# Moving twelve of sixteen output-projection tiles of a hybrid encoder layer into its attention loop

## Chip, cores and metric

The kernel runs on all 8 NeuronCores of one Trainium2 chip, one program per core with no exchange between cores. Four batches of 4096 tokens are split in two, so that a core owns 2048 tokens. The metric is the device time of the slowest core in microseconds.

## The reference, cut to what matters

```python
z = rms_norm(h, mix_norm) @ w_in                 # q, k, v, xr, xg
y_attn = block_attention(q, k, v)                # 8 query heads, 2 key heads, width 64, 4096 keys
y_lru = bidirectional_rglru(conv(xr)) * gelu(xg)
y = concatenate([rms_norm(y_attn, attn_out_norm), rms_norm(y_lru, lru_out_norm)])
h = h + y @ w_out                                # the output projection
h = h + square(relu(rms_norm(h, mlp_norm) @ w_up)) @ w_down
h = h + sigmoid(rms_norm(h, ple_norm) @ w_gate) * (p @ w_proj)
out = rms_norm(h, final_norm)
```

The norms of the two halves of `y` divide a token's row by its root mean square. The kernel multiplies the raw halves with `w_out` and applies the two factors per token when it adds the products to `h`.

## The kernel before

Each core first projects all 4096 tokens of its batch (queries for its own 2048 only), then runs the recurrent group, then attention, then the output projection, the MLP, and the gated embedding with the final norm.

A small scheduler (`Sched`) records every operation in program order, and each engine then carries out its own operations strictly in that order. An operation waits, by a semaphore for each engine, for the last writer of each buffer that it reads and for the readers and writers of each buffer that it writes (`Sched.op`, `_needs_sync`, line 90). Buffers are tracked whole: a read of some columns of a tile waits for the tile's last writer in program order, whatever columns that one wrote. Helpers record the operations, so the profile's lines are theirs: L297 is every matmul, L301 every PE transpose, L311 every ScalarE activation, L314 tensor-tensor operations, L318 tensor-scalar, L325 scalar-tensor-tensor, L329 copies, L332 reciprocals, L345 DMA issues.

**Attention** (lines 752 to 844) is one loop over `NIT` = 512 iterations. Iteration n belongs to query block qb = n // 128 (512 queries), to the head pair g = (n // 32) % 4, and to key tile kt = n % 32 (128 keys). The two heads of a pair lie on partitions 0 to 63 and 64 to 127. PSUM has 8 banks of 512 f32 columns: banks 0 to 3 hold two pairs of score tiles (`sprs`), banks 4 to 7 two pairs of output accumulators (`uprs`), and the head pairs take the accumulator pairs in turn. An iteration issues, in this order:

- on PE the two score matmuls of iteration n + 1 (`qk`, 64 partitions each);
- on ScalarE one exponential over both score banks of iteration n, 128x1024;
- on PE the two value matmuls of iteration n into the accumulators (65 columns of weights, of which the last gives the softmax sum in partition 64);
- whatever `todo` holds for this iteration.

After the last key tile of a head pair `epi1` (line 788) takes the reciprocal of each of the two rows of sums on DVE, straight from PSUM, and has a DMA on SP's queue spread each over 64 partitions (`bcs`). Eight iterations later `epi2` (line 794) does three DVE operations for each head: the product of accumulator and `bcs`, its square into `ysq`, and its product with the norm's gain into `YA[hh]`. `YA[hh]` is one tile per head over all 2048 tokens, of which a query block fills a quarter. Fourteen iterations after a block's last pair `epi3` (line 804) sums the squares with 32 one-column matmuls into a score bank, and DVE copies 4 columns to `ssq_a`. After the last iteration the three run at once.

```python
if g == 3:
    d3 = n if last else n + 14
    todo.setdefault(d3, []).append(lambda bp, qb=qb: epi3(qb, bp))
```

**The output projection** (line 918) comes after the loop. For each of 16 token tiles (128 tokens) it issues 16 matmuls over 64 partitions (8 heads, two halves of 512 columns) into one bank pair and 8 over 128 partitions (the recurrent group, `YL`) into another, then on DVE two scalar-tensor-tensor operations that read the bank pair, scale it by the token's factor and add `H[i]`, and on ScalarE the squares of `H[i]`, summed into `ssq_m`. Four bank pairs go round. Both factors come from a Sqrt on ScalarE and a reciprocal on DVE just ahead of it (lines 876 to 879). The weights of the MLP's first quarter (`load_w(0)`, line 868) are put on POOL's queue where attention's buffers are released. `nt_pre` and `nt_post` then normalise and transpose `H` for the MLP.

Of the kernel before, what the change touches and what calls it, by code (L numbers as in the profile page):

```python
# [239 lines left out]
def build_program(stop_after="G", dumps=()):  # L240
# [29 lines left out]
    with ExitStack() as es:  # L270
# [480 lines left out]
        if stop_n >= STAGE["B"]:  # L751
            YA = [AR.alloc(f"YA{i}", TOK, BF16) for i in range(8)]
            ssq_a = AR.alloc("ssq_a", 32, F32)
            PT = [AR.alloc(f"PT{i}", 1024, BF16) for i in range(3)]
            rd = [AR.alloc(f"rd{i}", 512, F32) for i in range(2)]
            bcs = [AR.alloc(f"bcs{i}", 512, F32) for i in range(2)]
            y0 = [AR.alloc(f"y0{i}", 512, F32) for i in range(2)]
            ysq = AR.alloc("ysq", 8 * 512, BF16)
            if stop_n >= STAGE["G"]:
                WoA = AR.alloc("WoA", 8 * 1024, BF16)  # L760
                WoL = AR.alloc("WoL", 4 * 1024, BF16)
                dma("pool", WoA.v(0, [[1024, 8], [1, 1024]], np_=64),
                    w_out[0:512, :].rearrange("(h p) n -> p h n", p=64), "wo", [], [WoA])
# [24 lines left out]
            def epi1(up):  # L788
                for h2 in range(2):
                    recip(rd[h2].c(0, 512, p0=64, np_=1), PS(up[h2], 0, [[1, 512]], p0=64, np_=1), [PB[up[h2]]], [rd[h2]])  # L790
                    src = bass.AP(rd[h2].base.tensor, 64 * rd[h2].pstep + rd[h2].off, [[rd[h2].pstep, 1], [0, 64], [1, 512]])
                    dma("sp", bcs[h2].c(0, 512, np_=64), src, f"bc{h2}", [rd[h2]], [bcs[h2]])

            def epi2(qb, g, up, bp):
                for h2 in range(2):
                    hh = g * 2 + h2
                    tt("dve", y0[h2].c(0, 512, np_=64), PS(up[h2], 0, [[1, 512]], np_=64), bcs[h2].c(0, 512, np_=64),
                       ALU.mult, [PB[up[h2]], bcs[h2]], [y0[h2]])
                    tt("dve", ysq.c(hh * 512, (hh + 1) * 512, np_=64), y0[h2].c(0, 512, np_=64), y0[h2].c(0, 512, np_=64),
                       ALU.mult, [y0[h2]], [ysq])  # L800
                    ts("dve", YA[hh].c(qb * 512, (qb + 1) * 512, np_=64), y0[h2].c(0, 512, np_=64),
                       prm.c(P_AG + hh, P_AG + hh + 1, np_=64), ALU.mult, [y0[h2], prm], [YA[hh]])
# [12 lines left out]
            for n in range(NIT):
                qb, g, kt = n // 128, (n // 32) % 4, n % 32
                up = uprs[(n // 32) % 2]
                sp = sp_cur
                if n + 1 < NIT:
                    sp_cur = sprs[1] if sp is sprs[0] else sprs[0]  # L820
                    qk(n + 1, sp_cur)
                pt = PT[ptn[0] % 3]
                ptn[0] += 1
                act(pt.full(), PS(sp[0], 0, [[1, 1024]]), AF.Exp, [PB[sp[0]], PB[sp[1]], misc], [pt],
                    bias=misc.c(M_NB, M_NB + 1), scale=scale)
                vx = VX[kt // 4]
# [24 lines left out]
        if stop_n >= STAGE["G"]:  # L851
# [17 lines left out]
            junk2 = [AR.alloc(f"junk2_{i}", D, BF16) for i in range(2)]  # L869
            j2n = [0]  # L870
# [5 lines left out]
            act(ssq_a.c(16, 32), ssq_a.c(0, 16), AF.Sqrt, [ssq_a], [ssq_a], scale=1.0 / 512, bias=EPS)  # L876
            recip(ssq_a.c(16, 32), ssq_a.c(16, 32), [ssq_a], [ssq_a])
            act(ssq_l.c(16, 32), ssq_l.c(0, 16), AF.Sqrt, [ssq_l], [ssq_l], scale=1.0 / 512, bias=EPS)
            recip(ssq_l.c(16, 32), ssq_l.c(16, 32), [ssq_l], [ssq_l])
# [338 lines left out]
```

How the kernel before makes its waits and increments, by code:

```python
        def run(e, eng):  # L118
            waited = {}
            for o in streams[e]:
                need = {}
                for d, raw in o.deps.items():
                    if not self._needs_sync(o, d, raw):
                        continue
                    s = engsem[d.eng]
                    if need.get(s, (0,))[0] < d.sigval:
                        need[s] = (d.sigval, s)
                for k, v in o.dma_waits.items():
                    s = dmasem[k]
                    if need.get(s, (0,))[0] < v:
                        need[s] = (v, s)
                for s, (v, _) in need.items():
                    if waited.get(s, 0) < v:
                        eng.wait_ge(s, v)
                        waited[s] = v
                inst = o.fn(eng)
                if o.dma_key is not None:
                    inst.then_inc(dmasem[o.dma_key], 16)
                elif o.signal:
                    inst.then_inc(engsem[o.eng], 1)
            if e == "sp":
                for k in final_keys:
                    eng.wait_ge(dmasem[k], self.dma_count[k] * 16)
```

## Time and profile before

| what | value |
|---|---|
| median of 3 runs | 1921.04 us (1919.99 to 1922.33) |
| the profiled execution | 1921.14 us |
| its span, slowest core (7) | 1919.6 us |
| spans of the 8 cores | 1911.6 to 1919.6 us |
| busy share PE, DVE, ACT | 74%, 45%, 53% |
| chain that ended last | PE 48%, ACT 26%, DVE 12%, issue 9%, DMA 3% |

The span runs from the first to the last instruction, and the time of the execution is 1.5 us more. All times in the rows are from the start of the span on core 7, in us. The chain is the work that ended last, followed back from the last instruction to what released it. PE is TensorE's matmuls, PEld its weight loads, ACT is ScalarE, DVE is VectorE.

### The profile page before, as it was taken

Reading aid. Unit: us, or ns where it says so; the run is one execution under the profiler, and the core shown is the slowest. Engines: PE = TensorE matmul, PEld = TensorE weight load, DVE = VectorE, ACT = ScalarE, POOL = GpSimd, SP = SyncE. Lnnn points to the kernel's source line nnn. Section 1 sums busy time; section 2 is a strip of 40 time slices with the busy share of each in tenths; the row PEclk is TensorE's granted clock in tenths of the full one; section 3 lists DMA queues with packets and bytes.
Section 4 is the critical chain, followed back from the end, with each engine's and each line's share of the span. In section 5 each row is a group of like instructions: output and inputs, shape, how many; then the busy total and the mean of one; then the engine's idle time right before and its main releaser. Section 6 shows DMA issues by size and latency. Waiting matters only on the chain.

```text
span 1919.6 us, 20223 instructions; the slowest of 8 cores (1911.6 to 1919.6 us)
## 1 busy us (share of the span) xinstructions
PE 1429.1 (74%) x6816; PEld 564.6 (29%) x6816; DVE 867.4 (45%) x1102; ACT 1024.2 (53%) x1253; POOL 18.8 (1%) x47
## 2 busy tenths in 40 slices
PE   1588765535347777778777777978999999987744
PEld 1344432212112222222222212334444444443322
DVE  2677765786732322332232224455333333345444
ACT  3344555566569999998998981211111111234444
POOL 1000000000000000000000000000000000000000
PEclk9888887767679999999999997988999999988877
DMA  7322310000071221131122117050140222100111
GB/s 187 92 61 61 100 22 1 0 1 0 11 208 6 10 8 6 6 12 6 6 9 9 6 11 111 0 88 1 18 69 4 44 45 44 23 12 33 44 44 44
DMA packets 37877, 70.17 MB, mean 37 GB/s; under 512 B 12688, under 2 KB 14864, under 8 KB 37776
## 3 DMA queue, kind: packets, MB, share of 16 engines
q1 hardware_dynamic: 21808, 43.70, 12.8%
q0 software_dynamic: 15968, 25.17, 8.4%
q8 instruction: 57, 0.93, 0.2%
q14 instruction: 44, 0.36, 0.1%
HBM read 81.44 MB, written 8.39 MB: 47 GB/s over the span
## 4 chain that ended last, share of the span: by engine, by line
PE 48%; ACT 26%; DVE 12%; issue 9%; DMA 3%; DVEq 0%; ACTq 0%; POOL 0%; POOLq 0%; SPq 0%
PE ps L297 47%; ACT arena L311 24%; DVE arena L314 6%; DMA arena<-w_in 3%; DVE arena L325 3%; ACT L311 2%; DVE arena L318 2%; PE ps L301 1%; DVE arena L348 1%; DVE arena L332 0%; DVE arena L339 0%; DMA arena<-arena 0%; DVEq L134 0%; ACTq L134 0%; DVE arena L329 0%
## 5 line engine op out<-in xcount | busy, mean ns | idle before, releaser
L297 PE MATMUL ps<-arena 128*128 128x512 bf16 (+5 forms) x6176 | 1375.8, 381 | 373.4 <-ACT arena L311 179.5
L297 PEld LDWEIGHTS ps<-arena 128*128 128x128 bf16 (+2 forms) x6176 | 517.8, 101 | 1216.9 <-issue 827.8
L311 ACT ACTIVATE arena<-ps,arena 128x1024 bf16<-128x1024 f32 (+1 forms) x576 | 622.9, 1113 | 131.8 <-PE ps L297 115.0
L311 ACT ACTIVATE arena<-ps 128x512 f32<-128x512 f32 (+7 forms) x304 | 155.1, 538 | 403.3 <-PE ps L297 390.7
L311 ACT ACTIVATE arena<-arena 128x1024 bf16<-128x1024 f32 (+8 forms) x232 | 171.2, 745 | 255.6 <-DVE arena L325 118.9
L314 DVE TENSOR_TENSOR arena<-arena 128x512 bf16<-128x512 f32 (+7 forms) x378 | 233.5, 635 | 162.8 <-ACT arena L311 130.1
L332 DVE RECIPROCAL arena<-ps 1x512 f32<-1x512 f32 x32 | 105.1, 3320 | 350.7 <-PE ps L297 350.7
L314 DVE TENSOR_TENSOR arena<-ps,arena 128x1024 bf16<-128x1024 bf16 (+2 forms) x144 | 120.3, 835 | 126.9 <-DMA arena<-arena 99.1
L314 DVE TENSOR_TENSOR arena<-arena,ps 128x1024 f32<-128x1024 f32 (+1 forms) x67 | 78.4, 1173 | 129.1 <-PE ps L297 129.1
L301 PE MATMUL ps<-arena 128*128 128x128 bf16 x640 | 60.6, 254 | 95.5 <-DVE arena L318 89.1
L311 ACT ACT_TABLE_LOAD x61 | 78.3, 1283 | 99.9 <-PE ps L297 66.3
L325 DVE SCALAR_TENSOR_TENSOR arena<-arena 128x1024 f32<-128x1024 f32 x80 | 98.3, 1229 | 20.1 <-ACT arena L311 15.6
L318 DVE TENSOR_SCALAR arena<-arena 128x1024 bf16<-128x1024 f32 (+3 forms) x150 | 81.4, 547 | 22.3 <-ACT arena L311 11.1
L301 PEld LDWEIGHTS ps<-arena 128*128 128x128 bf16 x640 | 47.8, 113 | 115.9 <-issue 111.7
L325 DVE SCALAR_TENSOR_TENSOR arena<-ps,arena 128x1024 f32<-128x1024 f32 x32 | 41.1, 1284 | 48.5 <-PE ps L297 48.5
L348 DVE TENSOR_TENSOR_SCAN arena<-arena 128x1024 f32<-128x1024 f32 x24 | 55.9, 2331 | 2.5
L332 DVE RECIPROCAL arena<-arena 128x1 f32<-128x1 f32 (+3 forms) x90 | 15.4, 172 | 69.9 <-ACT arena L311 69.9
L325 DVE SCALAR_TENSOR_TENSOR arena<-arena,ps 128x1024 f32<-128x1024 f32 x16 | 19.5, 1221 | 44.2 <-ACT arena L311 35.0
L329 DVE CAST arena<-arena 128x1024 bf16<-128x1024 f32 (+2 forms) x18 | 11.4, 635 | 45.1 <-ACT arena L311 45.0
L339 DVE TENSOR_REDUCE arena<-arena 128x2 f32<-128x128 f32 (+1 forms) x48 | 20.0, 416 | 21.8 <-ACT arena L311 20.1
L311 ACT ACTIVATION_READ_ACCUMULATOR arena<-arena 128x1 f32 x80 | 15.4, 192 | 0.0
L345 POOL DMA_DIRECT2D arena<-w_up x4 | 3.5, 876 | 899.6 <-PE ps L297 899.6
(16 smaller groups left out, 21.2 us busy)
## 6 DMA issues: line engine op xcount, KB each, us to landing
arena<-x_own SPq DMA_DIRECT2D x32, 512.0 KB, 11.0
arena<-x_oth SPq DMA_DIRECT2D x16, 512.0 KB, 3.7
arena<-w_up POOLq DMA_DIRECT2D x4, 2048.0 KB, 17.4
arena<-w_down POOLq DMA_DIRECT2D x4, 2048.0 KB, 22.4
out<-arena SPq DMA_DIRECT2D x16, 512.0 KB, 2.6
arena<-arena SPq DMA_DIRECT2D x32, 128.0 KB, 7.8
arena<-w_in SPq DMA_DIRECT2D x8, 384.0 KB, 4.5
arena<-w_in POOLq DMA_DIRECT2D x8, 256.0 KB, 6.2
```

The lines of the kernel that those rows point to most:

```text
L297: S.op("pe", lambda e: e.matmul(out, lhsT=lhsT, rhs=rhs, start=start, stop=stop), bufs(rd), bufs(wr))
L301: S.op("pe", lambda e: e.transpose(out=out, in_=in_, identity=ident), bufs(rd), bufs(wr))
L311: S.op("act", lambda e: e.activation(out=out, in_=in_, func=func, **kw), bufs(rd), bufs(wr))
L314: S.op(eng, lambda e: e.tensor_tensor(out=out, in0=in0, in1=in1, op=op), bufs(rd), bufs(wr))
L318: S.op(eng, lambda e: e.tensor_scalar(out=out, in0=in0, scalar1=s1, scalar2=None, op0=op0), bufs(rd), bufs(wr))
L325: S.op("dve", lambda e: e.scalar_tensor_tensor(out=out, in0=in0, scalar=scalar, in1=in1, op0=op0, op1=op1), bufs(rd), bufs(wr))
L329: S.op(eng, lambda e: e.tensor_copy(out=out, in_=in_), bufs(rd), bufs(wr))
L332: S.op("dve", lambda e: e.reciprocal(out=out, in_=in_), bufs(rd), bufs(wr))
L339: S.op("dve", lambda e: e.tensor_reduce(out=out, in_=in_, axis=axis, op=op), bufs(rd), bufs(wr))
L345: S.op(q, lambda e: e.dma_start(out=out, in_=in_), bufs(rd), bufs(wr), dma_key=key)
L348: S.op("dve", lambda e: e.tensor_tensor_scan(out=out, data0=d0, data1=d1, initial=init, op0=ALU.mult, op1=ALU.add), bufs(rd), bufs(wr))
```

## The change

PSUM is divided anew: all head pairs accumulate in banks 4 and 5 (`UP`), and banks 6 and 7 (`DP`) belong to the output projection. So that the next pair can use banks 4 and 5, `epi1` first copies both accumulators with their row of sums to SBUF (`UC`, two sets in turn), and reciprocal, product and square work there. During query blocks 1 to 3 the output projection of the block before is laid out by iteration number (`dsched`): a token tile takes 28 iterations, with one matmul after the value matmuls in 24 of them, and DVE's scalar-tensor-tensor after the 16th and 24th. Each block's factors get a Sqrt and a reciprocal of their own at its 16th iteration (`d_rstd_a`); those of the recurrent group come before the loop. The squares of the 12 tiles go from ScalarE to DVE. Four tiles stay after the loop.

```diff
-            rd = [AR.alloc(f"rd{i}", 512, F32) for i in range(2)]
-            y0 = [AR.alloc(f"y0{i}", 512, F32) for i in range(2)]
+            UC = [[AR.alloc(f"UC{p}{h}", 512, F32) for h in range(2)] for p in range(2)]
...
+                act(ssq_l.c(16, 32), ssq_l.c(0, 16), AF.Sqrt, [ssq_l], [ssq_l], scale=1.0 / 512, bias=EPS)
+                recip(ssq_l.c(16, 32), ssq_l.c(16, 32), [ssq_l], [ssq_l])
...
-            uprs = [(4, 5), (6, 7)]
+            UP = (4, 5)
+            DP = (6, 7)
...
+            def epi1(par):
                 for h2 in range(2):
-                    recip(rd[h2].c(0, 512, p0=64, np_=1), PS(up[h2], 0, [[1, 512]], p0=64, np_=1), [PB[up[h2]]], [rd[h2]])
...
+                    uc = UC[par][h2]
+                    cp("dve", uc.c(0, 512, np_=65), PS(UP[h2], 0, [[1, 512]], np_=65), [PB[UP[h2]]], [uc])
+                for h2 in range(2):
+                    uc = UC[par][h2]
+                    recip(uc.c(0, 512, p0=64, np_=1), uc.c(0, 512, p0=64, np_=1), [uc], [uc])
+                    src = bass.AP(uc.base.tensor, 64 * uc.pstep + uc.off, [[uc.pstep, 1], [0, 64], [1, 512]])
+                    dma("sp", bcs[h2].c(0, 512, np_=64), src, f"bc{h2}", [uc], [bcs[h2]])
...
+            def d_attn(i, half, hh):
+                mm(PS(DP[half], 0, [[1, 512]]), YA[hh].c(i * 128, (i + 1) * 128, np_=64),
+                   WoA.c(hh * 1024 + half * 512, hh * 1024 + half * 512 + 512, np_=64), hh == 0, hh == 7,
+                   [YA[hh], WoA], [PB[DP[half]]])
...
+            def d_stt(i, ssq_t):
+                stt(H[i].full(), PS(DP[0], 0, [[1, 1024]]), ssq_t.c(16 + i, 17 + i), H[i].full(), ALU.mult, ALU.add,
+                    [PB[DP[0]], PB[DP[1]], ssq_t, H[i]], [H[i]])
...
+            def d_rstd_a(qb_):
+                c0 = qb_ * 4
+                act(ssq_a.c(16 + c0, 20 + c0), ssq_a.c(c0, c0 + 4), AF.Sqrt, [ssq_a], [ssq_a], scale=1.0 / 512, bias=EPS)
+                recip(ssq_a.c(16 + c0, 20 + c0), ssq_a.c(16 + c0, 20 + c0), [ssq_a], [ssq_a])
...
+                for qb_ in range(1, 4):
+                    at(qb_ * 128 + 15, lambda qb_=qb_: d_rstd_a(qb_ - 1))
+                    for j in range(4):
+                        i = (qb_ - 1) * 4 + j
+                        base = qb_ * 128 + 16 + 28 * j
+                        for k in range(8):
+                            at(base + k, lambda i=i, k=k: d_attn(i, 0, k))
+                            at(base + 8 + k, lambda i=i, k=k: d_attn(i, 1, k))
+                        at(base + 16, lambda i=i: d_stt(i, ssq_a))
+                        for k in range(4):
+                            at(base + 17 + k, lambda i=i, k=k: d_lru(i, 0, k))
+                            at(base + 21 + k, lambda i=i, k=k: d_lru(i, 1, k))
+                        at(base + 25, lambda i=i: (d_stt(i, ssq_l), d_ssq_dve(i)))
...
                 for f_ in todo.pop(n, []):
                     f_(sp)
+                for f_ in dsched.pop(n, []):
+                    f_()
                 if kt == 31:
-                    epi1(up)
+                    epi1(par)
...
-            for i in range(16):
+            for i in range(12, 16):
                 pa = next_pair()
```

`d_lru` is the like of `d_attn` for the 8 matmuls of the recurrent group over 128 partitions, and `d_ssq_dve` squares `H[i]` with a summing scalar-tensor-tensor.

## Rows read from the trace of the kernel before

**Rows 1.** Busy time by stage: us, then PE, PEld, DVE, ACT, POOL; PEclk, DMA share, GB/s.

```profile
595.00:707.00 112.00, 88.80 (x390) 23.11 (x388) 30.29 (x24) 106.44 (x98) 0.00 (x0) 1.00 0.23 8
```

**Rows 2.** The chain that ended last, in attention: start, us, what.

```profile
642.21 0.14 issue
642.34 0.96 PE ps L297 x4
...
643.38 1.12 ACT arena L311
```

**Rows 3.** Timeline, same stretch: start, us, engine, line, operation, [idle before, releaser].

```profile
642.34 1.92 PE L297 MATMUL ps<-arena 128*65 128x512 bf16 x8 [0.38 <-ACT arena L311]
642.86 0.10 PEld L297 LDWEIGHTS ps<-arena 64*128 64x128 bf16 x2 [0.41 <-issue]
```

**Rows 4.** Timeline of the output projection on DVE: first operation of tiles 1 and 15.

```profile
1179.39 1.28 DVE L325 SCALAR_TENSOR_TENSOR arena<-ps,arena 128x1024 f32<-128x1024 f32 x1 [2.19 <-PE ps L297]
...
1254.85 1.28 DVE L325 SCALAR_TENSOR_TENSOR arena<-ps,arena 128x1024 f32<-128x1024 f32 x1 [2.20 <-PE ps L297]
```

**Rows 5.** The chain that ended last, in the MLP.

```profile
1313.10 387.69 PE ps L297 x1792
```

**Rows 6.** Timeline at the end of the first head pair.

```profile
586.87 0.91 PE L297 MATMUL ps<-arena 128*65 128x512 bf16 x4 [0.38 <-ACT arena L311]
587.35 6.57 DVE L332 RECIPROCAL arena<-ps 1x512 f32<-1x512 f32 x2 [40.39 <-PE ps L297]
...
597.80 0.68 DVE L314 TENSOR_TENSOR arena<-ps,arena 64x512 f32<-64x512 f32 x1 [3.89 <-DMA arena<-arena]
...
599.20 0.47 DVE L318 TENSOR_SCALAR arena<-arena 64x512 bf16<-64x512 f32 x1
...
601.96 0.68 DVE L314 TENSOR_TENSOR arena<-ps,arena 64x512 f32<-64x512 f32 x1 [2.28 <-DMA arena<-arena]
```

**Rows 7.** Groups by form, whole span: busy us, mean ns of one, idle before.

```profile
L332 DVE RECIPROCAL arena<-ps 1x512 f32<-1x512 f32 x32 | 105.1, 3320 | 350.7 <-PE ps L297 350.7
...
L314 DVE TENSOR_TENSOR arena<-ps,arena 64x512 f32<-64x512 f32 x32 | 21.9, 683 | 99.1 <-DMA arena<-arena 99.1
L318 DVE TENSOR_SCALAR arena<-arena 64x512 bf16<-64x512 f32 x32 | 15.1, 472 | 0.0
...
L332 DVE RECIPROCAL arena<-arena 128x1 f32<-128x1 f32 x48 | 7.6, 157 | 51.6 <-ACT arena L311 51.6
...
L332 DVE RECIPROCAL arena<-arena 128x10 f32<-128x10 f32 x16 | 3.5, 216 | 6.5 <-ACT arena L311 6.5
...
L311 ACT ACTIVATE arena<-arena 128x4 f32<-128x4 f32 x8 | 1.6, 199 | 19.2 <-DVE arena L318 19.1
```

**Rows 8.** Timeline of ScalarE in the recurrent group, around a change of table.

```profile
502.56 1.11 ACT L311 ACTIVATE arena<-ps,arena 128x1024 f32<-128x1024 f32 x1 [3.21 <-PE ps L297]
503.70 1.28 ACT L311 ACT_TABLE_LOAD   x1
...
504.99 2.00 ACT L311 ACTIVATE arena<-arena 128x1024 f32<-128x1024 f32 x2
```

**Rows 9.** Timeline of ScalarE around the sum of squares of block 0.

```profile
712.66 2.12 ACT L311 ACTIVATE arena<-ps,arena 128x1024 bf16<-128x1024 f32 x2 [0.18 <-PE ps L297]
716.31 2.12 ACT L311 ACTIVATE arena<-ps,arena 128x1024 bf16<-128x1024 f32 x2 [1.53 <-PE ps L297]
719.27 1.11 ACT L311 ACTIVATE arena<-ps,arena 128x1024 bf16<-128x1024 f32 x1 [0.84 <-PE ps L297]
720.81 2.12 ACT L311 ACTIVATE arena<-ps,arena 128x1024 bf16<-128x1024 f32 x2 [0.42 <-PE ps L297]
```

**Rows 10.** Issue and first use of the MLP's weights; queue, KB each, us to landing.

```profile
1147.12 0.88 POOL L345 DMA_DIRECT2D arena<-w_up  x1 [615.56 <-PE ps L297]
...
1274.47 15.33 PE L297 MATMUL ps<-arena 128*128 128x512 bf16 x64
...
arena<-w_down POOLq DMA_DIRECT2D x4, 2048.0 KB, 22.4
```

More of the change, by code:

```diff
@@ L768, in build_program @@
                     dma("sp", H[i].full(), x_own[i * 128:(i + 1) * 128, :], f"hx{i // 4}", [], [H[i]])
+                ssq_m = AR.alloc("ssq_m", 48, F32)
+                junk2 = [AR.alloc(f"junk2_{i}", D, BF16) for i in range(2)]
+                j2n = [0]
+                act(ssq_l.c(16, 32), ssq_l.c(0, 16), AF.Sqrt, [ssq_l], [ssq_l], scale=1.0 / 512, bias=EPS)
+                recip(ssq_l.c(16, 32), ssq_l.c(16, 32), [ssq_l], [ssq_l])
             sprs = [(0, 1), (2, 3)]
             spn = [0]
-            uprs = [(4, 5), (6, 7)]
+            UP = (4, 5)
+            DP = (6, 7)
             ptn = [0]
@@ L786, in qk, with epi2 @@
                        QT[qb].c(g * 512, (g + 1) * 512, p0=64 * h2, np_=64), True, True, [kT, QT[qb]], [PB[sp[h2]]])
-            def epi1(up):
+            def epi1(par):
                 for h2 in range(2):
-                    recip(rd[h2].c(0, 512, p0=64, np_=1), PS(up[h2], 0, [[1, 512]], p0=64, np_=1), [PB[up[h2]]], [rd[h2]])
-                    src = bass.AP(rd[h2].base.tensor, 64 * rd[h2].pstep + rd[h2].off, [[rd[h2].pstep, 1], [0, 64], [1, 512]])
-                    dma("sp", bcs[h2].c(0, 512, np_=64), src, f"bc{h2}", [rd[h2]], [bcs[h2]])
-            def epi2(qb, g, up, bp):
+                    uc = UC[par][h2]
[5 more added lines that the diff above has]
+                    dma("sp", bcs[h2].c(0, 512, np_=64), src, f"bc{h2}", [uc], [bcs[h2]])
+            def epi2(qb, g, par, bp):
                 for h2 in range(2):
                     hh = g * 2 + h2
[L797 to L802, printed above, removed]
+                    uc = UC[par][h2]
+                    tt("dve", uc.c(0, 512, np_=64), uc.c(0, 512, np_=64), bcs[h2].c(0, 512, np_=64),
+                       ALU.mult, [uc, bcs[h2]], [uc])
+                    tt("dve", ysq.c(hh * 512, (hh + 1) * 512, np_=64), uc.c(0, 512, np_=64), uc.c(0, 512, np_=64),
+                       ALU.mult, [uc], [ysq])
+                    ts("dve", YA[hh].c(qb * 512, (qb + 1) * 512, np_=64), uc.c(0, 512, np_=64),
+                       prm.c(P_AG + hh, P_AG + hh + 1, np_=64), ALU.mult, [uc, prm], [YA[hh]])
             def epi3(qb, bp):
@@ L809, in epi3, with d_lru @@
                 cp("dve", ssq_a.c(qb * 4, qb * 4 + 4), PS(bp[0], 0, [[1, 4]]), [PB[bp[0]]], [ssq_a])
+            def d_attn(i, half, hh):
+                mm(PS(DP[half], 0, [[1, 512]]), YA[hh].c(i * 128, (i + 1) * 128, np_=64),
+                   WoA.c(hh * 1024 + half * 512, hh * 1024 + half * 512 + 512, np_=64), hh == 0, hh == 7,
+                   [YA[hh], WoA], [PB[DP[half]]])
+            def d_lru(i, half, cc):
+                mm(PS(DP[half], 0, [[1, 512]]), YL[cc].c(i * 128, (i + 1) * 128),
+                   WoL.c(cc * 1024 + half * 512, cc * 1024 + half * 512 + 512), cc == 0, cc == 3,
+                   [YL[cc], WoL], [PB[DP[half]]])
@@ new lines, in d_stt, with d_ssq_dve @@
+            def d_stt(i, ssq_t):
+                stt(H[i].full(), PS(DP[0], 0, [[1, 1024]]), ssq_t.c(16 + i, 17 + i), H[i].full(), ALU.mult, ALU.add,
+                    [PB[DP[0]], PB[DP[1]], ssq_t, H[i]], [H[i]])
+            def d_ssq_dve(i):
+                jk = junk2[j2n[0] % 2]
+                j2n[0] += 1
+                S.op("dve", lambda e: e.scalar_tensor_tensor(out=jk.full(), in0=H[i].full(), scalar=1.0, in1=H[i].full(),
+                                                             op0=ALU.mult, op1=ALU.mult, accum_out=ssq_m.c(i, i + 1)),
+                     bufs([H[i]]), bufs([jk, ssq_m]))
@@ L816, in build_program @@
                 qb, g, kt = n // 128, (n // 32) % 4, n % 32
-                up = uprs[(n // 32) % 2]
+                par = (n // 32) % 2
                 sp = sp_cur
@@ L828, in build_program @@
                 for h2 in range(2):
-                    mm(PS(up[h2], 0, [[1, 512]], np_=65), vx.c(vo + 65 * h2, vo + 65 * h2 + 65),
-                       pt.c(512 * h2, 512 * h2 + 512), kt == 0, kt == 31, [vx, pt], [PB[up[h2]]])
+                    mm(PS(UP[h2], 0, [[1, 512]], np_=65), vx.c(vo + 65 * h2, vo + 65 * h2 + 65),
+                       pt.c(512 * h2, 512 * h2 + 512), kt == 0, kt == 31, [vx, pt], [PB[UP[h2]]])
                 for f_ in todo.pop(n, []):
                     f_(sp)
+                for f_ in dsched.pop(n, []):
+                    f_()
                 if kt == 31:
-                    epi1(up)
+                    epi1(par)
                     last = (n + 1 >= NIT)
                     d2 = n if last else n + 8
-                    todo.setdefault(d2, []).append(lambda bp, qb=qb, g=g, up=up: epi2(qb, g, up, bp))
+                    todo.setdefault(d2, []).append(lambda bp, qb=qb, g=g, par=par: epi2(qb, g, par, bp))
                     if g == 3:
@@ L843, in build_program @@
                             f_(sp)
-            assert not todo
-            AR.release(*PT, *rd, *bcs, *y0, ysq, *QT, *KT, *VX)
+            assert not todo and not dsched
+            AR.release(*PT, *bcs, *UC[0], *UC[1], ysq, *QT, *KT, *VX)
             if stop_n == STAGE["B"]:
@@ L855, in next_bank @@
                 return next_pair()[0]
-            ssq_m = AR.alloc("ssq_m", 48, F32)
             WU = [AR.alloc(f"WU{i}", 8 * 1024, BF16) for i in range(1)]
@@ L868, in build_program @@
             load_w(0)
-            junk2 = [AR.alloc(f"junk2_{i}", D, BF16) for i in range(2)]
-            j2n = [0]
             def sq_accum(src, dst_t, col):
@@ L875, in sq_accum @@
                 act(jk.full(), src.full(), AF.Square, [src], [jk, dst_t], accum=dst_t.c(col, col + 1))
[L876 to L879, printed above, removed]
+            d_rstd_a(3)
             HN = []
```

4 lines of the change are left out of this document (added).

## The prediction

> **What bounds it.** The table of stages is read first: in attention no engine is full. In 112 us ScalarE is busy for 106.4 in 98 records (pairs of them overlap a little) and PE for 88.8 [rows 1]. So the chain of waits decides, and there the reader sees a ring: value and score matmuls 0.96 us, an exponential 1.12, 0.14 until PE starts again [rows 2]. It closes in 2.30 us (0.96, 0.08 of hand-over up to 643.38, 1.12, 0.14). Exponential n releases value matmuls n; behind them on PE stand the score matmuls that exponential n + 2 waits for. Two such rings run interleaved, so an iteration costs 1.15 us. PE's four matmuls lie inside the ring, though PE idles 0.38 us in it [rows 3]: whatever is put between value and score matmuls lengthens the ring. The output projection after the loop is bounded by PE; a tile takes (1254.85 - 1179.39) / 14 = 5.39 us [rows 4].
>
> **Removed.** 12 tiles x 5.39 = **-64.7 us**. Their ScalarE squares lay beside PE, and DVE has room for them.
>
> **Matmuls in the loop.** 12 x 24 = 288 iterations get one more 512-column matmul, issued after the value and before the score matmuls. One in a stream costs 387.69 / 1792 = 0.216 us [rows 5]. It is in the ring, and a ring is two iterations: +0.108 each, x 288 = **+31.1 us**. An iteration goes from 1.15 to 1.26. Below: nothing, if it fitted into PE's idle time; the ring speaks against it. Above: going from 128-partition value matmuls to 64-partition score matmuls takes 0.52 us from the first value matmul to the score weights' load [rows 3], more than 2 x 0.216 by 0.09. The new matmul has the form of one neighbour, so it adds no further change of form; if each did, +0.045 x 288 = 13 us more. I take 31.1, as the ring gives it.
>
> **One accumulator pair.** Let t = 0 be the start of a head pair's last value matmuls. DVE sees the first bank at 0.48 [rows 6]. Two copies follow that the trace does not show; the nearest rows are 0.68 (PSUM source) and 0.47 (SBUF only) [rows 7], and I take 0.65, near the first because the source is PSUM. They end at 1.85. The second value matmul of the next pair would start at about 1.4 and starts at 1.9: 0.5 us of ring, at 15 ends of pairs, **+7.5 us** (2 with 0.47, 9 with 0.68). At the very end the copies stand on the path: **+1.3**.
>
> **The factors.** d_rstd_a puts a Sqrt between exponentials in three blocks. A change of table is 1.28 us, and exponential, load and next activation follow each other at 502.56, 503.70 and 504.99 with no gap [rows 8]. Two loads and an activation of four columns (0.2 [rows 7]) make 2.8: x 3 = **+8.4 us**. The Trainium skill ("ScalarE: Activation LUTs", What ACT_TABLE_LOAD costs) puts a drain of about 1.38 us on top of each load; by it the sum would be 8.3 us longer. The Sqrt of the recurrent group runs before the loop while ScalarE waits for PE: nothing, and 0.3 if that cover is gone. epi3 gets its squares 1.3 us later, of which 0.5 is hidden behind the later value matmuls: between 0 and 0.8, I take 0.5, **+1.5** for three.
>
> **What is queued behind the reciprocals.** Each engine works in order, so everything behind epi1 on DVE waits for two reciprocals, 6.57 us [rows 6]. They move from PSUM to SBUF, which no row of this size shows; but small ones in SBUF take (216 - 157) / 9 = 6.6 ns an element and this one 3320 / 512 = 6.5 [rows 7], so I keep 3.29 each. They end at t = 8.45. The product for head 0 starts 7.1 us after its reciprocal in rows 6 (597.80 against 590.6) and for head 1 8.0 (601.96 against 593.9), because of the broadcast DMAs on SP's queue; a head's three operations take 1.87 (597.80 to 599.67). So YA of head 0 is written at 5.15 + 7.1 + 1.87 = 14.1 and of head 1 at 8.45 + 8.0 + 1.87 = 18.3. PE has score matmuls behind each projection matmul, hence a late one stops the ring. In each of blocks 1 to 3:
> - Iteration 32: the first scalar-tensor-tensor of tile 0 stands directly behind the reciprocals. It reads banks 6 and 7 from 8.5 to 9.8. The matmul of iteration 33 writes them and would run at about 3.1; it runs at 9.9. Stall 6.8.
> - Iteration 60: no reciprocal ahead, and iteration 60 has no matmul of its own. Nothing.
> - Iteration 69, behind the pair end at 63: done at 9.8, and next needed at 72, which is about 12. Nothing. But the matmul of iteration 75 reads YA[3], whose last writer in program order is epi2 of iteration 71, though it wrote other tokens. It would run at 15.8 and gets the tile at 18.4. Stall 2.6.
> - Iteration 97, behind the pair end at 95: done at 9.8, needed at 100, about 7.0. Stall 2.9. Then iteration 105 reads YA[5], written at 18.4; it would now run at 16.2. Stall 2.2 more.
>
> That is 14.5 us; some 0.2 of each is slack between the two rings, so 13.8, x 3 = **+41.4 us**. With faster broadcasts (7.1 for both) it is 0.9 less at each YA stall, 5 in all; if the two YA waits were not there, 14 less.
>
> **The clock.** After the sum of squares PE comes back at a lower granted clock, and the exponentials then stand 1.54 apart [rows 9]. From 712.66 to 720.81 there are 5 exponentials in 8.15 us instead of 5.75: 1.35 of the loss is the gap itself (1.53 idle against 0.18), 1.05 the slow stretch behind it. Four new gaps of a block are as long or longer (the Sqrt, 33, 75, 100 with 105): 4 x 1.1 x 3 = **+13.2 us**. Between 0 and double, as in the changed loop an iteration has a matmul more to slow down.
>
> **Hidden.** The MLP's first weights are issued at 1147.12 and first used at 1274.47 [rows 10]; with the stage 64.7 shorter there are still 62 us between, against 22.4 from issue to landing for the slower of the two loads [rows 10]. Cost nothing.
>
> **Sum.** -64.7 + 31.1 + 7.5 + 1.3 + 8.4 + 1.5 + 41.4 + 13.2 = +39.7. The profiled execution took 1921.1, as good as the median of 1921.0: **1961 us**, slower by 2.1%. About 0.2% (4 us) can be told from no change.
>
> **Rivals.**
> *The reciprocals in SBUF are fast* (the faster side). Were a 1x512 reciprocal in SBUF as quick as other DVE operations there, 0.47 us [rows 7], the pair would end at 2.9, the first operation at 4.2, iteration 33 would lose 1.2, and no YA write would be late. Then: -64.7 + 31.1 + 7.5 + 8.4 + 3.6 for the stalls, 3.3 for the clock after the Sqrt alone, and -4.4 at the end of attention, where copies (1.3) and quick reciprocals (-5.7) are on the path. That is -15, **1906**. For: no row shows this size in SBUF. Against: 6.6 ns an element. 0.10.
> *They take half*, 1.66 us. They end at 5.2, the first operation at 6.5; iteration 33 loses 3.4, the YA tiles come at 15.1 and are not late. -64.7 + 31.1 + 7.5 + 8.4 + 10.2 + 6.6 - 2.0 = -2.9, **1918**. This is where the sign turns: above 1.7 us the change costs time. The same slope in the small rows speaks against it. The Trainium skill would have it so ("VectorE: DVE Perf Modes", What auto-detection actually checks): one source and the destination both in SBUF allow two elements per cycle. By that rule the small reciprocals too would be quick; the trace does not agree (6.6 ns an element against 6.5). 0.04.
> *The projection matmul fits into PE's idle time.* All else stays: 1961 - 31 = **1930**. For: 0.38 us idle [rows 3]; against: that idle time comes before the value matmuls, not where the new one stands. 0.08.
> *The clock stays low in the loop*: the new gaps follow each other, and a slow iteration is 1.54 against 1.15 even without the new matmul. If a third of the 384 iterations ran so, 128 x 0.39 = 50 us take the place of the 13: **1998**. For: four gaps a block; against: rows 9 show the clock back after two iterations. 0.06.
>
> **From this to the numbers.** The forecast has 0.72: its own range, with copies at 0.47, no clock loss and quicker broadcasts (-5.5, -13, -5), is 1937, and with a shape change per matmul and twice the clock loss (+13, +13) 1987. The range of 1926 to 1992 takes in the hidden matmul. Faster: 0.10 and the larger part of the 0.04, 0.12; same 0.04; slower 0.84.
>
> **What would show it.** The after profile should have exponentials 1.26 us apart where a projection matmul stands between; an idle PE of some 6 us behind DVE L325 just after each first pair of blocks 1 to 3; PE waiting for L318 some 18 us after the second and third pair ends; reciprocals of 3.3 us from arena; 6 more table loads; 12 tiles fewer after the loop. I am wrong if the reciprocals are under 1.7 us, if the spacing stays at 1.15, or if PE is not held behind DVE.

## The result, and the profile after

The changed kernel takes **1964.74 us** (median of 10 runs, 1963.07 to 2059.59) against 1921.14 for the kernel before in as many; the ratio is 1.0228 [1.0217, 1.0240], so it is slower by 43.6 us. The profiled execution took 1964.57 us, its slowest core (2) 1963.0. 1961 was forecast. Ranges and medians, here and below, are of all runs, of which some were disturbed and took longer; the ratios and their intervals are of the undisturbed ones.

Two stretches hold all of it. From the first to the last exponential of attention: 598.0 us before (core 7), 705.6 after (core 2; 701.8 on cores 1, 3, 5 and 7), **+107.6**. From there to the end of the span: 772.9 before, 709.6 after, **-63.3**. By query block the loop took 148.8, 150.1, 150.1, 149.0 before and 150.1, 184.7, 185.3, 185.6 after: block 0, which has no projection in it, is nearly as it was.

What engines waited for in the whole span shows a new kind of wait. The kernel before, then the changed one; the columns are engine and line <- releaser: us in total, times, longest:

```profile
PE ps L297 <- DVE arena L318: 16.1, 1, 16.1
...
PE ps L297 <- DVE arena L329: 12.1, 11, 1.6
```

```profile
PE ps L297 <- DVE arena L325: 29.6, 6, 7.2
PE ps L297 <- DVE arena L318: 26.7, 6, 16.1
PE ps L297 <- DVE arena L329: 19.1, 36, 1.6
```

PE never waited for L325 in attention before; now it does six times, for 29.6 us, and five times more for L318 (26.7 - 16.1 = 10.6; the one of 16.1 is in both).

The ring, in block 1 where every iteration has a projection matmul (chain of waits, as [rows 2]):

```profile
739.79 1.12 ACT arena L311
740.91 0.14 issue
741.05 1.18 PE ps L297 x5
...
742.31 1.12 ACT arena L311
```

Between an exponential and the next but one there are now five matmuls in 1.18 us where four took 0.96 [rows 2]. The ring closes in 742.31 - 739.79 = 2.52 instead of 2.30: 1.26 us an iteration, as forecast.

The first head pair's end in block 1 (timeline, as [rows 6]):

```profile
744.05 1.28 DVE L329 COPY arena<-ps 65x512 f32<-65x512 f32 x2 [23.08 <-PE ps L297]
...
744.88 0.38 PE L297 MATMUL ps<-arena 128*65 128x512 bf16 x1 [0.19 <-DVE arena L329]
745.36 6.56 DVE L332 RECIPROCAL arena<-arena 1x512 f32<-1x512 f32 x2
...
748.84 3.67 SPq L345 DMA_DIRECT2D arena<-arena  x2
751.95 1.28 DVE L325 SCALAR_TENSOR_TENSOR arena<-ps,arena 128x1024 f32<-128x1024 f32 x1
...
753.90 5.32 PE L297 MATMUL ps<-arena 64*128 64x512 bf16 x17 [7.17 <-DVE arena L325]
...
754.64 1.11 ACT L311 ACTIVATE arena<-ps,arena 128x1024 bf16<-128x1024 f32 x1 [7.22 <-PE ps L297]
...
756.60 1.11 ACT L311 ACTIVATE arena<-ps,arena 128x1024 bf16<-128x1024 f32 x1 [0.84 <-PE ps L297]
```

What matters here is the order on DVE: copies, both reciprocals, and only then the operation that frees banks 6 and 7. PE stands still for 7.17 us and ScalarE with it. This comes three times, once a block. The other three waits of a block, in the same view (ends of pairs 2 and 3):

```profile
808.26 1.47 DVE L314 TENSOR_TENSOR arena<-arena 64x512 f32<-64x512 f32 x2 [2.37 <-DMA arena<-arena]
...
810.28 1.68 PE L297 MATMUL ps<-arena 64*128 64x512 bf16 x8 [2.46 <-DVE arena L318]
...
845.89 5.34 PE L297 MATMUL ps<-arena 64*128 64x512 bf16 x18 [2.71 <-DVE arena L325]
...
854.49 1.67 PE L297 MATMUL ps<-arena 64*128 64x512 bf16 x8 [1.28 <-DVE arena L318]
```

The factors of block 0 (timeline of ScalarE and DVE, as [rows 8] and [rows 9]):

```profile
717.99 1.11 ACT L311 ACTIVATE arena<-ps,arena 128x1024 bf16<-128x1024 f32 x1 [2.22 <-PE ps L297]
...
719.13 1.28 ACT L311 ACT_TABLE_LOAD   x1
...
720.42 0.20 ACT L311 ACTIVATE arena<-arena 128x4 f32<-128x4 f32 x1
720.64 1.28 ACT L311 ACT_TABLE_LOAD   x1
...
721.94 2.12 ACT L311 ACTIVATE arena<-ps,arena 128x1024 bf16<-128x1024 f32 x2
```

Exponentials stand 721.94 - 717.99 = 3.95 us apart; 1.15 is usual, so this costs 2.8. Groups by form (as [rows 7]):

```profile
L332 DVE RECIPROCAL arena<-arena 1x512 f32<-1x512 f32 x32 | 104.9, 3315 | 0.5
...
L311 ACT ACT_TABLE_LOAD x67 | 86.0, 1283 | 85.4 <-PE ps L297 50.1 <-DVE arena L329 19.8 <-DMA arena<-gqk 8.5
...
L329 DVE COPY arena<-ps 65x512 f32<-65x512 f32 x32 | 20.6, 682 | 203.5 <-PE ps L297 203.5
```

The clock, in stretches of block 1: before a gap, in it, behind it and after that, then behind the gap at 845 (us, then PE, PEld, DVE, ACT, POOL busy; PEclk, DMA share, GB/s):

```profile
739.00:743.00 4.00, 3.70 (x19) 0.86 (x18) 0.00 (x0) 3.37 (x4) 0.00 (x0) 1.00 0.00 0
744.00:753.90 9.90, 2.32 (x10) 0.67 (x11) 9.12 (x5) 2.74 (x3) 0.00 (x0) 0.84 0.38 12
753.90:759.50 5.60, 5.32 (x17) 1.33 (x18) 1.76 (x3) 3.47 (x4) 0.00 (x0) 0.67 0.78 25
759.50:765.00 5.50, 4.89 (x22) 1.45 (x22) 2.72 (x4) 4.88 (x5) 0.00 (x0) 1.00 0.00 0
845.90:850.50 4.60, 4.60 (x15) 0.85 (x15) 2.95 (x5) 2.46 (x3) 0.00 (x0) 0.63 0.90 27
```

Behind a stretch in which PE was mostly idle it comes back at a granted clock of 0.63 to 0.67 on average, so for much of it at 1.2 GHz, and is then without a pause the bound (4.60 busy of 4.60). The first exponentials stand 1.95 us apart there (754.64 and 756.60 above) instead of 1.26. Over the whole loop the mean granted clock is 0.93, where it was 0.99 before.

The end of attention. The MLP's weights leave later than before [rows 10], and PE waits for the last head's product, which comes through copies, reciprocals and broadcast:

```profile
1253.85 0.88 POOL L345 DMA_DIRECT2D arena<-w_up  x1 [723.13 <-PE ps L297]
...
1271.33 1.47 DVE L314 TENSOR_TENSOR arena<-arena 64x512 f32<-64x512 f32 x2 [1.93 <-DMA arena<-arena]
...
1272.94 3.57 PE L297 MATMUL ps<-arena 64*128 64x1 bf16 x38 [17.69 <-DVE arena L314]
```

### The profile page after: what moved, and what is told of

Read it like the earlier page. It is cut to its first block, busy times and chain, and to the rows that moved or that the text cites. A ratio compares the mean times of both kernels' runs of the same rounds, so it can differ in the third digit from the quotient of the medians.

```text
span 1963.0 us, 20223 instructions; the slowest of 8 cores (1955.5 to 1963.0 us)
## 1 busy us (share of the span) xinstructions
PE 1442.2 (73%) x6722; PEld 553.7 (28%) x6816; DVE 903.2 (46%) x1161; ACT 1021.6 (52%) x1238; POOL 18.8 (1%) x47
## 4 chain that ended last, share of the span: by engine, by line
PE 48%; ACT 18%; DVE 15%; issue 12%; DMA 6%; DVEq 0%; ACTq 0%; POOL 0%; SPq 0%; POOLq 0%
PE ps L297 46%; ACT arena L311 15%; DVE arena L314 6%; DMA arena<-arena 4%; DVE arena L325 3%; ACT L311 3%; DMA arena<-w_in 3%; DVE arena L332 2%; DVE arena L318 2%; PE ps L301 1%; DVE arena L329 1%; DVE arena L348 0%; DVEq L134 0%; DVE arena L339 0%; ACTq L134 0%
## 5 line engine op out<-in xcount | busy, mean ns | idle before, releaser
L297 PE MATMUL ps<-arena 128*128 128x512 bf16 (+4 forms) x6082 | 1387.5, 387 | 403.8 <-ACT arena L311 158.0
L297 PEld LDWEIGHTS ps<-arena 128*128 128x128 bf16 (+2 forms) x6176 | 506.0, 101 | 1270.5 <-issue 904.1
L314 DVE TENSOR_TENSOR arena<-arena 128x512 bf16<-128x512 f32 (+9 forms) x410 | 255.3, 639 | 239.8 <-ACT arena L311 130.7
L311 ACT ACTIVATE arena<-arena 128x1024 bf16<-128x1024 f32 (+8 forms) x223 | 159.3, 721 | 220.5 <-DVE arena L325 68.3
L332 DVE RECIPROCAL arena<-arena 128x1 f32<-128x1 f32 (+4 forms) x125 | 120.9, 977 | 81.2 <-ACT arena L311 80.7
L325 DVE SCALAR_TENSOR_TENSOR arena<-ps,arena 128x1024 f32<-128x1024 f32 x32 | 41.1, 1283 | 211.1 <-PE ps L297 210.8
L329 DVE COPY arena<-ps 65x512 f32<-65x512 f32 (+3 forms) x53 | 25.7, 514 | 208.1 <-PE ps L297 206.7
L314 DVE TENSOR_TENSOR arena<-ps,arena 128x1024 bf16<-128x1024 bf16 (+2 forms) x112 | 98.4, 879 | 29.4 <-PE ps L301 24.3
L325 DVE SCALAR_TENSOR_TENSOR arena<-arena 128x1024 f32<-128x1024 f32 x80 | 98.3, 1229 | 20.1 <-ACT arena L311 15.5
L318 DVE TENSOR_SCALAR arena<-arena 128x1024 bf16<-128x1024 f32 (+3 forms) x150 | 81.4, 547 | 22.8 <-ACT arena L311 11.5
L325 DVE SCALAR_TENSOR_TENSOR arena<-arena,ps 128x1024 f32<-128x1024 f32 x16 | 19.5, 1221 | 43.8 <-ACT arena L311 34.7
L838 DVE SCALAR_TENSOR_TENSOR arena<-arena 128x1024 bf16<-128x1024 f32 x12 | 14.7, 1226 | 1.3
L311 ACT ACTIVATION_READ_ACCUMULATOR arena<-arena 128x1 f32 x68 | 13.2, 194 | 0.0
## 6 DMA issues: line engine op xcount, KB each, us to landing
arena<-x_own SPq DMA_DIRECT2D x32, 512.0 KB, 10.6
```

What stands on the lines that cost most here:

```text
L297: S.op("pe", lambda e: e.matmul(out, lhsT=lhsT, rhs=rhs, start=start, stop=stop), bufs(rd), bufs(wr))
L311: S.op("act", lambda e: e.activation(out=out, in_=in_, func=func, **kw), bufs(rd), bufs(wr))
L314: S.op(eng, lambda e: e.tensor_tensor(out=out, in0=in0, in1=in1, op=op), bufs(rd), bufs(wr))
L318: S.op(eng, lambda e: e.tensor_scalar(out=out, in0=in0, scalar1=s1, scalar2=None, op0=op0), bufs(rd), bufs(wr))
L325: S.op("dve", lambda e: e.scalar_tensor_tensor(out=out, in0=in0, scalar=scalar, in1=in1, op0=op0, op1=op1), bufs(rd), bufs(wr))
L329: S.op(eng, lambda e: e.tensor_copy(out=out, in_=in_), bufs(rd), bufs(wr))
```

## Experiments

The theory: the loop grew because a matmul in the ring costs 0.108 us, because four DVE results a block come late (two behind reciprocals in DVE's queue, two behind the broadcasts, on tiles whose old part alone is read), because of the Sqrts, and because the clock falls behind each gap. The rivals of the prediction stand against it, and a hidden price of the bank division.

"Loop" is from first to last exponential; all 512 are in the records of every core (701.8 to 705.6 us in the changed kernel; before, 596.3 on core 1 and 598.0 on the others). Ratios are to the kernel before, run on the same chip beside it. It ran anew beside e1 to e4, beside e5 to e8, and beside e9 and e10, so runs of different groups are compared by ratio and by loop.

### e1: the banks and copies alone

```diff
-                for qb_ in range(1, 4):
+                for qb_ in range(0):
...
-            d_rstd_a(3)
+            for q_ in range(4):
+                d_rstd_a(q_)
...
-            for i in range(12, 16):
+            for i in range(16):
```

> The changed kernel with all 16 projection tiles back behind the loop: one accumulator pair, copies to SBUF and reciprocals there, nothing else. Theory (the copies delay the second value matmul at each pair's end by 0.5 us in the ring, and stand on the path at the very end): 7.5 + 1.3 more than before, 1930 us. Rival (the copies are hidden, since the trace of before has PE idle between iterations): 1921 to 1923 us.

Measured: 1940.41 us, ratio 1.0079 [1.0052, 1.0106]; the total misses the expected 1930. The loop took 607.3 to 607.4 us on six cores, +9.3 to +11.0, where the theory has 9.0 in it (7.5 and 1.5). On cores 2 and 3 it took 613.8: their granted clock was 0.81 from 943 to 1101. The whole grew by more, 15 us by the ratio. That rest lies behind the loop, which took 772.9 to 774.7 us before and takes 774.6 (core 5) to 787.8 (core 0) here. Of the edit only the copies and the factors taken block by block stand there; the differences between cores go with the granted clock. Around and behind the wait at the end of attention it was 0.50 for 24 us on cores 2, 3 and 5, as in the kernel before, and they take 774.6 to 774.9. It was 0.50 for 27 us on cores 4 and 6 (777.7 and 777.8) and for 37 us on core 7 (781.4). Cores 0 and 1 had stretches at 0.81 after 1763 besides (787.8 and 781.1). What made the low clock last longer stays open. The rival of a hidden price in the bank division falls: 9 to 11 us of 107.6.

### e2: one YA tile for each head and query block

```diff
-            YA = [AR.alloc(f"YA{i}", TOK, BF16) for i in range(8)]
+            YA = [[AR.alloc(f"YA{i}_{q}", 512, BF16) for q in range(4)] for i in range(8)]
```

with every use indexed by head and block.

> The changed kernel with each head's YA kept as four tiles, one per query block, so that a projection matmul waits only for the block that it reads. Theory (the waits at iterations 75 and 105 are for a write of other tokens): both gaps vanish, 3.7 us a block and the slow stretch behind each, 12 to 20 us in three blocks, 1945 to 1953 us; the gaps at 33 and 100 stay. Rival (what is late there is the reciprocals' queue on DVE as such): the next DVE result is as late, no change, 1963 to 1967 us.

Measured: 1952.08 us (1951.45 to 1952.92), ratio 1.0137 [1.0114, 1.0159]; loop 688.4 to 690.2, so 11.6 to 17.2 shorter. Both are as expected. PE's waits:

```profile
PE ps L297 <- DVE arena L325: 28.1, 6, 6.7
...
PE ps L297 <- DVE arena L318: 16.1, 1, 16.1
```

The five waits for L318 are gone, the six for L325 stand. The two waits on YA were false: the matmul read tokens written a block earlier, and waited since the tile is tracked whole. 10.6 us of what went were PE's idle time; the rest is put down to the slow clock behind the waits.

### e3: the projection matmul ahead of the value matmuls

```diff
+                for f_ in dpre.pop(n, []):
+                    f_()
                 vx = VX[kt // 4]
```

where `dpre` takes the matmuls out of `dsched`: they are issued after the score matmuls of iteration n + 1, where PE would wait for the exponential.

> The changed kernel with the projection matmul issued behind the score matmuls and ahead of the value matmuls, where PE waits for ScalarE, and nothing else moved. Theory (the matmul costs only because it stands inside the ring of exponential, value matmuls, score matmuls): the ring is back at 2.30 us per two iterations, 25 to 31 us less, 1934 to 1940 us, exponentials 1.15 us apart. Rival (PE has no room: changes of form and the matmul fill it anyway): 1.22 to 1.26 us apart, 1955 to 1965 us.

Measured: 1952.43 us, ratio 1.0135 [1.0107, 1.0164]; the total was missed, the spacing was not. The chain in the stretch where every iteration has a projection matmul:

```profile
735.03 2.21 PE ps L297 x10
737.24 0.09 issue
737.33 2.21 PE ps L297 x10
```

Ten matmuls, two iterations with five each, in 2.30 us: 1.15 an iteration, though there is as much work as in the changed kernel. So the 0.108 was the price of the place in the ring. PE is now the chain itself, full but for 0.09. Yet of 31.1 us only 14 to 16 came back (the loop is 689.6 where it was 705.6, and 687.5 where it was 701.8). The waits say why:

```profile
PE ps L297 <- DVE arena L325: 34.5, 6, 7.6
PE ps L297 <- DVE arena L318: 30.4, 9, 16.1
```

40.2 us on late results have become 48.8. A matmul that comes sooner waits longer for a result whose time DVE and the DMAs set, and the mean granted clock of the loop is 0.92 where it was 0.93 (core 6 of e3, core 2 of the changed kernel).

### e4: the tiles laid on the head pairs

```diff
-                        base = qb_ * 128 + 16 + 28 * j
+                        base = qb_ * 128 + 32 * j
+                        for k in range(4):
+                            at(base + k, lambda i=i, k=k: d_lru(i, 0, k))
+                            at(base + 4 + k, lambda i=i, k=k: d_lru(i, 1, k))
+                        at(base + 8, lambda i=i: d_stt(i, ssq_l))
                         for k in range(8):
...
+                            hh = (2 * j + k) % 8
+                            at(base + 9 + k, lambda i=i, k=k, hh=hh: d_attn(i, 0, hh, k))
+                            at(base + 17 + k, lambda i=i, k=k, hh=hh: d_attn(i, 1, hh, k))
+                        at(base + 25, lambda i=i: (d_stt(i, ssq_a), d_ssq_dve(i)))
...
-                    d2 = n if last else n + 8
+                    d2 = n if last else n + 10
```

A tile's two operations now fall 8 and 25 iterations behind a pair's end, never next to the reciprocals, and the heads that the last pair writes come last.

> The changed kernel with the token tiles laid out on the 32 iterations of a head pair: recurrent-group matmuls at 0 to 7, their scalar-tensor-tensor at 8, attention matmuls at 9 to 24 with the newest heads last, scalar-tensor-tensor and square at 25, product of accumulator and broadcast at 9 instead of 7. Theory (PE stalls because single DVE results stand behind two reciprocals): the four gaps a block vanish, 41 us of stalls and some 10 of slow clock, 1910 to 1918 us, faster than before. Rival (DVE is too full in the loop, or the clock stays low for another reason): stalls turn up elsewhere, over 1940 us.

Measured: 1909.51 us, ratio 0.9912 [0.9885, 0.9940]: the expectation holds, and the change is now a gain. Loop 645.5, 56 to 60 shorter. PE's waits hold no line for L325, and for L318 only that of before:

```profile
PE ps L297 <- DVE arena L329: 20.1, 36, 1.6
PE ps L297 <- DVE arena L318: 16.2, 1, 16.2
```

The loop is 645.5 - 607.3 = 38.2 us longer than that of e1, against 31.1 + 8.4 = 39.5 for ring and factors. So all but these two and the banks was late DVE results and what followed from them. On core 2 PE's idle time for them was 40.2 and 60.1 went, on core 5 37.1 and 56.3: 19 to 20 us are the slow iterations behind the gaps and what else they shift. The mean granted clock of the loop is 0.98, as in e1.

### e5: the reciprocals made short

```diff
-                    recip(uc.c(0, 512, p0=64, np_=1), uc.c(0, 512, p0=64, np_=1), [uc], [uc])
+                    ts("dve", uc.c(0, 512, p0=64, np_=1), uc.c(0, 512, p0=64, np_=1), 0.001, ALU.mult, [uc], [uc])
```

> The changed kernel with each of the two 1x512 reciprocals replaced by a product with a constant of the same shape in place (the division by the softmax sums is left out), to see what their 3.3 us are worth. Theory (everything behind epi1 on DVE waits for them): the prediction's own price for quick reciprocals, 1906 us (1898 to 1914), no gap of PE behind DVE at 75, 100 and 105 and about 1 us left at 33. Rival (the broadcast DMAs decide, which take 7 to 8 us either way): the gaps at 75 and 105 stay, and half of the one at 33, over 1935 us.

Measured: 1920.55 us (10 runs, 1917.14 to 1990.67), ratio 0.9974 [0.9949, 0.9999]; loop 658.4 to 660.9. The expected 1906 was missed. The reciprocals do carry 41 to 47 us of the loop. The gap at 33 is down to 0.9 us (three waits for L325, 2.6 us in all), as expected, and those at 75 and 100 are gone; but that at 105 stays. End of pair 3 in block 1 (timeline):

```profile
825.82 0.76 DVE L318 TENSOR_SCALAR arena<-arena 1x512 f32<-1x512 f32 x2
...
826.37 1.09 SPq L345 DMA_DIRECT2D arena<-arena  x2
...
833.33 1.47 DVE L314 TENSOR_TENSOR arena<-arena 64x512 f32<-64x512 f32 x2 [4.06 <-DMA arena<-arena]
...
837.48 1.47 DVE L314 TENSOR_TENSOR arena<-arena 64x512 f32<-64x512 f32 x2 [2.28 <-DMA arena<-arena]
...
839.49 5.34 PE L297 MATMUL ps<-arena 64*128 64x512 bf16 x18 [2.25 <-DVE arena L318]
```

Both broadcasts are issued within 1.09 us, yet the second head's product starts 4.15 us after the first's. They land one after the other (833.24 and 837.38). With reciprocals of 3.3 us the spacing was 808.26 - 804.02 = 4.24, so the pause between the reciprocals had been hidden behind the first broadcast. At the end of attention it is the same: products at 1218.85 and 1222.77.

### e6: the factors by Ln and Exp

```diff
-                act(ssq_a.c(16 + c0, 20 + c0), ssq_a.c(c0, c0 + 4), AF.Sqrt, [ssq_a], [ssq_a], scale=1.0 / 512, bias=EPS)
-                recip(ssq_a.c(16 + c0, 20 + c0), ssq_a.c(16 + c0, 20 + c0), [ssq_a], [ssq_a])
+                act(ssq_a.c(16 + c0, 20 + c0), ssq_a.c(c0, c0 + 4), AF.Ln, [ssq_a], [ssq_a], scale=1.0 / 512, bias=EPS)
+                act(ssq_a.c(16 + c0, 20 + c0), ssq_a.c(16 + c0, 20 + c0), AF.Exp, [ssq_a], [ssq_a], scale=-0.5)
```

> The changed kernel with the attention factors taken as exp(-0.5 ln(s / 512 + eps)) on ScalarE, in place of Sqrt and a reciprocal. Theory (what the factors cost is the change of table between exponentials, twice in each of three blocks): if Ln and Exp share a table, six loads fewer, 8 us and the slow stretch behind, 1949 to 1956 us. Rival (the gap is the wait for the sum of squares, whatever the function): the gap at iteration 15 stays at 3.9 us, 1963 to 1966 us.

Measured: 1960.07 us, ratio 1.0181 [1.0152, 1.0211]; a gain of 4.7 us by the medians, 9 by the ratios, whose intervals are up to 6 us to either side; the loop is 3.1 to 8.5 us shorter (697.1 to 698.7). The total misses the expected 1949 to 1956, so less was gained than expected. The step itself did what it should (timeline; the groups count 61 table loads where there were 67):

```profile
718.14 1.11 ACT L311 ACTIVATE arena<-ps,arena 128x1024 bf16<-128x1024 f32 x1 [2.21 <-PE ps L297]
719.16 0.49 ACT L311 ACTIVATE arena<-arena 128x4 f32<-128x4 f32 x2
719.70 1.11 ACT L311 ACTIVATE arena<-ps,arena 128x1024 bf16<-128x1024 f32 x1
```

The exponentials are 1.56 apart, not 3.95. That is 2.4 us in each of three blocks, 7.2 with nothing else changed. As in e3, part of a gain can go into the waits and slow iterations behind it.

### e7 to e9: the parts together

e7 is e4 with the matmuls of e3; e8 adds e6.

> The aligned layout together with the projection matmul ahead of the value matmuls. Theory (in e3 the ring gave back 31 us and the fixed times of DVE's results took 19 of them again; aligned, nothing waits for those): 1909.5 less 31, 1876 to 1883 us. Rival (at 1.15 us an iteration the results behind the reciprocals are late again): gaps of PE behind DVE at 9, 15 or 16 of each group of 32, 1890 to 1905 us.

Measured: 1883.77 us, ratio 0.9786 [0.9759, 0.9812]; loop 616.5 to 618.9. That is a microsecond above the expected range, and PE again never waits for L325. With no late result, taking the matmuls out of the ring gives 27 to 29 us of loop, not 14 to 16.

> Aligned, matmul ahead, and factors by Ln and Exp. Theory (the terms are independent once no DVE result is late): 8 to 12 us less than e7, 1866 to 1874 us. Rival (Ln and Exp do not share a table with the loop's exponential): as e7 or slower.

Measured: 1872.80 us in the profiled execution; the three others took 1888.50, 1952.37 and 1955.76, which gives no interval, so the same kernel ran again.

> The kernel of e8 once more, since most of its timed runs were disturbed and it has no interval. Theory: 1872 to 1874 us, 10 to 12 us under e7. Rival (one lucky run): 1884 us, as e7.

Measured: 1872.89 us, ratio 0.9734 [0.9712, 0.9757]; loop 606.8 to 609.8, 7.7 to 11.9 less than in e7 core by core and 10 in the mean: here the factors give their full price of 8.4 and some of the slow iterations behind them. On cores 1, 3 and 5 the part behind the loop grew by 1.7 us (712.8 against 711.1). There the trace has a table load of 1.28 us in the chain at 1204.31 (core 1), behind the squares of the last tile and ahead of the MLP's norm; in e7 the one load (1188.21) comes before the last block's factors, beside PE's work, and the chain has none at that place.

### e10: the tail too

On top of e9, the recurrent part of the last four tiles goes into block 0's idle PE time, and while the last broadcasts are awaited PE multiplies heads 0 to 5 of tiles 12 to 14 into free banks:

```diff
+                for i, n0 in ((12, 73), (13, 82), (14, 105), (15, 114)):
+                    for k in range(4):
+                        at_mm(n0 + k, lambda i=i, k=k: d_lru(i, 0, k))
+                        at_mm(n0 + 4 + k, lambda i=i, k=k: d_lru(i, 1, k))
+                    at(n0 + 8, lambda i=i: d_stt(i, ssq_l))
...
+                        for i_ in (12, 13, 14):
+                            d_part(i_, LP[i_], range(6))
```

> As e8, with the recurrent-group part of the last four token tiles in the second half of block 0, with heads 0 to 5 of tiles 12 to 14 multiplied into free banks while PE waits for the last broadcasts, and with the last block's factor by Sqrt again. Theory (PE is idle for 18 us there and projection matmuls before that wait cost nothing): of the 27 us from the first to the last operation of the remaining projection some 11 are left, 1853 to 1859 us. Rival (PE comes back at the low clock and the early matmuls hold up the ring of block 0): 1862 to 1870 us.

Measured: **1855.48 us** (1853.83 to 1917.65), ratio 0.9643 [0.9624, 0.9663], as expected and the fastest. From the last exponential to the end it takes 697.6 us against 712.6 in e9. PE's wait there was 17.71 in e9 and is 9.92 here, with 38 matmuls ahead of it (timeline), two of attention and 36 of the three tiles:

```profile
1157.69 8.46 PE L297 MATMUL ps<-arena 128*65 128x512 bf16 x38 [0.49 <-ACT arena L311]
...
1176.08 9.55 PE L297 MATMUL ps<-arena 64*128 64x1 bf16 x52 [9.92 <-DVE arena L314]
```

## Why the prediction was right, step by step

The sign, the mechanism and 43.4 us (profiled executions) against a sum of 39.7 agree. The loop's terms made 103.1, measured 107.6; what lies behind it made -64.7 + 1.3 = -63.4, measured -63.3.

- **Matmuls in the loop**, +31.1: the spacing of 1.26 stands in the chain, and e3 shows that it is the place: 1.15 with the same matmuls elsewhere. The rival that they fit into PE's idle time was right about the room and wrong about where they stood.
- **One accumulator pair**, +7.5: a copy took 0.68, but two in a row 1.28 (744.05), as good as the 1.30 taken. At the pairs' ends of block 0 the exponentials are 1.69 apart, 0.54 more than usual, where 0.5 was taken. With epi3 it made 9.0; e1's loop shows 9.3 to 11.0.
- **The factors**, +8.4: 2.8 in each of three blocks, as the spacing of 3.95 shows; e9 gives back 10 us of loop. The Trainium skill ("ScalarE: Activation LUTs", What ACT_TABLE_LOAD costs) has a drain of about 1.38 us on top of each load; the trace does not agree, as the activations start at 720.42 and 721.94, 0.01 to 0.02 us after loads of 1.28.
- **The queue behind the reciprocals**: iteration 33 lost 7.17 us of PE's time (6.8 forecast), iteration 75 2.46 (2.6), iteration 100 2.71 (2.9). Iteration 105 lost 1.28, where 2.2 was forecast: PE came late to it by itself, as the iterations behind 100 ran at the low clock. The reciprocals took 3315 ns in SBUF, 3320 from PSUM. The rivals of a fast or halved reciprocal fall with this. By the Trainium skill ("VectorE: DVE Perf Modes", What auto-detection actually checks) one source and the destination in SBUF run at two elements per cycle, where firmware enables that for the operation. For the reciprocal the trace shows no such gain: 3315 against 3320 ns.
- **The clock**, +13.2: the mis-sized term. The loop's remainder after the other terms and PE's measured idle of 40.2 (41.4 forecast) is 107.6 - 31.1 - 7.5 - 8.4 - 1.5 - 40.2 = 18.9. That is a remainder and takes the errors of the other terms with it, but e4 gives 19 to 20 by another way. The allowance was taken from iterations at 1.54 against 1.15 [rows 9]. With one more matmul, at half the clock PE needs 1.95, which is 0.69 above 1.26 each, and one to four such iterations follow a gap. The rival of a clock that stays low was wrong by more: behind the gap at 753.90 it is back at 1.00 within 6 us, and the loss is not 50.
- **The hidden weights**: issued at 1253.85, first MLP matmul at 1318.43, 64.6 us between as against 22.4 to landing. Nothing, as forecast.
- **The rival's price, not the forecast's.** The quick reciprocal was put at 1906. By e5's ratio it is 0.9974 x 1921.1 = 1916. Its sum, like that of the halved reciprocal, leaves out the 1.5 of epi3, which is too little to explain this. The step that failed gave each head's product 7.1 to 8.0 us from its own reciprocal, as if broadcasts ran side by side. They follow each other by about 4 us. So the reciprocal's length from which the change costs time is below the 1.7 us of the prediction: with 0.38 us (825.82, two in 0.76) the change is barely ahead.

Left open: what sets the number of slow iterations behind a gap (one to four, differing by core and block), and whether broadcasts split otherwise would land together; neither was tried.

## What to carry to other kernels

Work put into a loop bounded by a ring of engines costs by where it stands in the issue order: the same 288 matmuls cost 0.108 us each between value and score matmuls, and almost nothing at the point where PE waits anyway (27 to 29 of 31 us came back in e7). List what each borrowed buffer waits for on in-order queues and on tiles tracked whole, and lay the new work away from the long operations; here that alone turned +2.3% into -0.9%. While a result still comes at a fixed late time, a quicker loop ahead of it pays only in part (14 to 16 of 31 us in e3), so the late results are to be taken away first.

## What the runs showed of the hardware

- Behind a wait of PE the granted clock was low (0.67 over 5.6 us behind one of 7.17, 0.63 over 4.6 us behind one of 2.71), and iterations took 1.95 instead of 1.26 us, one to four in a row. The waits of 37.1 to 40.2 us went with 19 to 20 us more.
- In e1 the granted clock was 0.81 on cores 2 and 3 over 158 us of the loop (943 to 1101); their loop took 613.8 us, that of the other cores 607.3 to 607.4.
- Two broadcasts of one partition over 64 (128 KB each), issued 0.6 us apart, released their readers about 4 us apart (833.33 and 837.48; 1218.85 and 1222.77).
- A reciprocal of 512 elements on one partition took 3.3 us whether its source was PSUM or SBUF; a product with a constant in its place 0.38.
- Ln and Exp ran between the loop's exponentials with no table load (61 loads against 67), which with the clock behind it was worth 8 to 12 us of loop once nothing else was late (e7 and e9).
